# A decoder layer on eight cores: k groups one place later, their second half evacuated by ScalarE, and two norms summed further on GpSimd

**Profile.** How to read it: one execution, slowest core, us unless ns; L and a number is a source line. 1 busy time by engine, 2 the same in 40 slices (tenths; PEclk the granted TensorE clock), 3 DMA queues, 4 the chain that set the end, 5 groups by cost and what they waited for, 6 DMA issues and landing times.

```text
span 3142.0 us, 42848 instructions; the slowest of 8 cores (3133.7 to 3142.0 us)
## 1 busy us (share of the span) xinstructions
PE 3081.2 (98%) x15047; PEld 1448.3 (46%) x15350; DVE 1185.6 (38%) x1880; ACT 950.6 (30%) x1637; POOL 480.5 (15%) x557
## 2 busy tenths in 40 slices
PE   6999999999999999999999999999999999999998
PEld 2544544444444454444444445444444444544443
DVE  2223744522321473541332156363232226536212
ACT  3122532521211253342121136153212114425211
POOL 0012111121201120122110112022120021112002
PEclk9999999999999999999999999999999999999999
DMA  8797343344753634334384455233457344322434
GB/s 169 119 160 126 63 91 118 60 74 79 141 98 65 105 69 84 108 68 86 58 173 73 73 92 108 49 113 62 88 102 145 64 84 89 81 68 55 89 69 105
DMA packets 56784, 292.32 MB, mean 93 GB/s; under 512 B 5632, under 2 KB 11136, under 8 KB 32256
## 3 DMA queue, kind: packets, MB, share of 16 engines
q0 software_dynamic: 39024, 251.35, 44.4%
q1 hardware_dynamic: 17552, 38.21, 3.8%
HBM read 495.78 MB, written 22.02 MB: 165 GB/s over the span
## 4 chain that ended last, share of the span: by engine, by line
PE 95%; DMA 2%; issue 1%; DVE 1%; ACT 1%; DVEq 0%; SPq 0%; ACTq 0%; POOLq 0%
PE psum_all L107 95%; DMA sb_slot<-w_in 1%; DMA sb_slot<-ffn_w 1%; PE psum_all L123 1%; DMA ov_xin<-x 0%; DVE sb_hT L419 0%; DVE sb_xT L419 0%; ACT ov_rawb L388 0%; DVE ov_kT L790 0%; DVE ov_kT L702 0%; ACT ov_zb L775 0%; DVE ov_nmx L1021 0%; ACT ov_rstd L413 0%; ACT ov_rstd L411 0%; ACT ov_uT L692 0%
## 5 line engine op out<-in xcount | busy, mean ns | idle before, releaser
L107 PE MATMUL psum_all<-sb_hT,sb_slot 128*128 128x512 bf16 x7507 | 1678.9, 380 | 29.8 <-DMA sb_slot<-ffn_w 7.7
L107 PEld LDWEIGHTS psum_all<-sb_hT,sb_slot 128*128 128x128 bf16 x7680 | 750.3, 98 | 922.0 <-issue 35.1
L107 PE MATMUL psum_all<-ov_gated,sb_slot 128*128 128x512 bf16 x2760 | 608.7, 379 | 3.6 <-DMA sb_slot<-ffn_w 0.6
L520 DVE TENSOR_TENSOR ov_gated<-psum_all,ov_sl 128x512 bf16<-128x512 f32 x352 | 243.3, 691 | 922.1 <-PE psum_all L107 869.2
L517 ACT ACTIVATE ov_sl<-psum_all 128x512 bf16<-128x512 f32 x352 | 210.2, 597 | 906.1 <-PE psum_all L107 857.7
L107 PEld LDWEIGHTS psum_all<-ov_gated,sb_slot 128*128 128x128 bf16 x2816 | 275.5, 98 | 333.3 <-issue 1.6
L388 ACT ACTIVATE ov_sqt<-sb_xT 128x512 bf16<-128x512 f32 x224 | 140.4, 629 | 545.5 <-DVE sb_xT L541 215.4
L395 POOL TENSOR_TENSOR ov_acc<-ov_acc,ov_sqt 128x512 f32<-128x512 f32 x180 | 212.1, 1178 | 480.1 <-ACT ov_sqt L388 477.4
L135 POOL DMA_DIRECT2D sb_slot<-ffn_w x176 | 95.5, 544 | 1222.0 <-PE psum_all L107 1076.5
L107 PE MATMUL psum_all<-sb_slot,sb_hT 128*128 128x512 bf16 x1002 | 232.1, 379 | 1.6 <-ACT ov_uT L692 0.5
L419 DVE SCALAR_TENSOR_TENSOR sb_hT<-sb_xT,sb_small,ov_rstd 128x512 bf16<-128x512 f32 x192 | 140.8, 792 | 30.2 <-ACT ov_rstd L413 30.2
(11 more groups left out here) (138 smaller groups left out, 1999.5 us busy)
## 6 DMA issues: line engine op xcount, KB each, us to landing
sb_slot<-ffn_w POOLq DMA_DIRECT2D x88, 1024.0 KB, 11.7
sb_slot<-ffn_w POOLq DMA_DIRECT2D x88, 704.0 KB, 7.3
sb_slot<-w_in POOLq DMA_DIRECT2D x40, 1024.0 KB, 13.1
out<-sb_xT SPq DMA_DIRECT2D x14, 1024.0 KB, 16.7
ov_xin<-x SPq DMA_DIRECT2D x12, 1024.0 KB, 13.7
sb_slot<-w_up_a POOLq DMA_DIRECT2D x8, 1024.0 KB, 13.1
sb_slot<-w_mix_out POOLq DMA_DIRECT2D x8, 1024.0 KB, 11.1
sb_slot<-kq_s POOLq DMA_DIRECT2D x8, 1024.0 KB, 5.1
```

What stands on the lines that cost most here:

```text
L107: ("ins", (lambda e, o=o, l=l, r=r, st=st, sp=sp: e.matmul(o, l, r, start=st, stop=sp)), i == n - 1)
L520: S.op("dve", lambda e, b3=b3, slt=slt, j=j, s=s: e.tensor_tensor(out=gated[:, j, sl(s)], in0=b3[:], in1=slt[:], op=ALU.mult), [bb3, slb[0 ...
```

**Starting point.**

| | before |
|---|---|
| time, median of 3 runs | 3143.51 us (3142.95 to 3742.75) |
| profiled execution, its time and span | 3143.91 us, 3142.0 us |
| spans of the eight cores | 3133.7 to 3142.0 us |
| granted TensorE clock, mean of the slowest core | 0.996 |
| TensorE matmuls, busy | 3081.2 us (98%) |
| VectorE, busy | 1185.6 us (38%) |
| ScalarE, busy | 950.6 us (30%) |
| GpSimd, busy | 480.5 us (15%) |
| chain that ended last | TensorE 95%, DMA 2% |

**Reference program.**

```
x = x + 0.5 * swiglu(rmsnorm(x, ffn1_norm), ffn1_w1, ffn1_w3, ffn1_w2)
x = x + hybrid_mixer(rmsnorm(x, mix_norm), ...)      # below
x = x + cross_attention(rmsnorm(x, xa_norm), rmsnorm(mem, mem_norm), ...)
x = x + 0.5 * swiglu(rmsnorm(x, ffn2_norm), ffn2_w1, ffn2_w3, ffn2_w2)
return rmsnorm(x, final_norm)

hybrid_mixer(h):
  q, k, v, r, a_code, u, ga, gb = split_cols(h @ w_in, IN_SIZES)
  log_a = log_sigmoid(a_code @ w_alpha + b_alpha) / 16
  o = rmsnorm(gla_chunked(q * 128**-0.5, k, v, log_a), gla_head_norm) * silu(r)   # 4 heads
  z = (trailing means of u over 2, 4, 8, 16 positions - u) @ pool_mix * pool_scale
  return (sigmoid(ga) * (o @ w_up_a) + sigmoid(gb) * (z @ w_up_b)) @ w_mix_out
rmsnorm(x, g): x * rsqrt(mean(x * x) + 1e-6) * g
```

**Change tried.** Three edits. In chunk 0 of the mixer each k group moves behind the next q group, so that the order is q0 q1 k0 q2 k1 q3 k2 k3 in place of q0 k0 q1 k1 q2 k2 q3 k3; the pooling of m still follows k group m. In chunk 1 the k groups are evacuated by ScalarE and not by VectorE. At the two seams the second chunk's norm adds six of its eight squares on GpSimd, not four, so that its sum takes three matmuls and not five.

```diff
         def k_group(m, s):
             bk, bb = group(wk_, m, s)
-            S.op("dve", lambda e: e.tensor_copy(out=kTt[:, m, sl(s)], in_=bk[:]), [bb], kT_b[s * 4:s * 4 + 4])
+            if s == 0:
+                S.op("dve", lambda e: e.tensor_copy(out=kTt[:, m, sl(s)], in_=bk[:]), [bb], kT_b[s * 4:s * 4 + 4])
+            else:
+                S.op("act", lambda e: e.activation(out=kTt[:, m, sl(s)], in_=bk[:], func=AF.Copy),
+                     [bb], kT_b[s * 4:s * 4 + 4])
...
         a_group(0)
         n1.apply()
+        q_group(0, 0)
         for m in range(4):
-            q_group(m, 0)
+            if m < 3:
+                q_group(m + 1, 0)
             k_group(m, 0)
             pool(m, 0)
...
-        nx1 = xnorm(O_G_XA, 1, bank=4, chain=4)
+        nx1 = xnorm(O_G_XA, 1, bank=4, chain=6)
...
-        nx1 = xnorm(O_G_FFN2, 1, chain=4)
+        nx1 = xnorm(O_G_FFN2, 1, chain=6)
```

**Estimate beforehand.** TensorE, busy 98% of the span, was taken to bound the kernel. Savings of 3.5 (k copy), 3.6 (weights) and 3.5 (matmuls) sum to 10.6 us, less 1.5 us for reappearing waits: 3134.5 us, between 3129.5 and 3142.0.

**After the run.** Change in run time: -0.37%.

| | before | after |
|---|---|---|
| time, median of 10 runs each on the same chip | 3144.70 us (3141.32 to 3742.75) | 3133.23 us (3130.91 to 3763.78) |
| ratio of the times | | 0.9963, 95% interval 0.9951 to 0.9975 |
| spans of the eight cores in the profiled execution | 3133.7 to 3142.0 us | 3125.2 to 3129.7 us |
| matmuls of the program (from the weight loads) | 15350 | 15334 |

The change makes the kernel faster by 11.5 us of the medians. The high ends of both ranges are disturbed executions, which the ratio leaves out.

A forecast was written before the change was run, and what follows sets the result against it.

The forecast's parts named there:

- Bound by TensorE: Whole kernel: TensorE busy 98% of the span, 95% of the chain that ended last; only fewer matmuls or waits shorten it.
- The k copy: Linear-attention loop, all four tiles: TensorE waits 4.3 us for k copies queued on VectorE; moving them to ScalarE saves 3.5 us.
- The weights of the first k group: First k group of a tile: TensorE waits for weights; a q group of 1.73 us in front saves 3.6 us.
- The removed matmuls: Second norm's sum of squares at both seams: 16 matmuls fewer over four tiles save 3.5 us; GpSimd's additions cost nothing.
- The prediction's margin: At the seam: GpSimd's sum of six squares ends by about 544.5, before the matmuls that start at 546.05.
- The reserve of 1.5 us: Whole kernel: 1.5 us taken off the summed saving of 10.6 us for waits that reappear elsewhere.
- 16 ScalarE copies each delaying an exponential: Slower side: 16 copies of 0.60 us on ScalarE could each delay exponentials TensorE needs next, 9.6 us; no separate chance given.

**Why the prediction was right.**

It named 3134.5 us and the kernel took 3133.2 us (ratio 0.9963, interval 0.9951 to 0.9975). The main cause is that TensorE, the engine that bounds this kernel, lost three stretches of about 4 us each, and next to nothing took them back: 4.3 us of waits for a late copy, up to 3.9 us of waits for weights, and 16 matmuls of 0.215 us. Each part alone measured a ratio of 0.9986 or 0.9987; the product of the three is 0.9959, inside the interval of the whole. On core 2, the slowest before, the parts sum to 4.3 + 3.9 + 3.4 = 11.6 us, beside 11.5 us between the medians. In the two profiled executions the four cores that had waited for weights became 11.5 to 16.8 us shorter, the other four, which had only the other two parts to win (7.7 us), 5.3 to 8.0 us. The 16.8 us are core 2's: 3.0 of them lie in the first 38 us, the start of the program, and 2.2 are not explained.

The number is nearer than its working. The prediction forecast 9.0 us less (9.1 us by its own sum) and 11.5 us were measured; the two times agree within 1.3 us partly because the kernel before took 3144.7 us in the median of ten runs and not the 3143.5 us that the prediction started from. That part is luck.

**Bound by TensorE: right.** On core 2 TensorE made up 95% of the chain that ended last before and 97% after, on core 0 96% and 99%. The engines that took on work, GpSimd (480.5 to 510.4 us busy) and ScalarE (950.6 to 958.1 us), show no new wait of TensorE in the trace of the whole change.

**The k copy: the mechanism right, the size too small.** In the kernel before, TensorE waited 1.1 us in each of four tiles for a bank whose k group VectorE had not yet copied. The prediction counted 3.5 of these 4.3 us and left the rest for pushing back what follows on ScalarE. With only the copies moved to ScalarE all 4.3 us went, on all eight cores, and the time fell to 0.9986 (interval 0.9975 to 0.9997). That the place in VectorE's queue was the reason, and not the bank or the exponentials, is shown by the kernel before with the pooling additions ahead of the copy cut: the copies stayed on VectorE, the copy of the group that starts at 336 us began at 338.4 us and not at 340.6 us, and the waits were gone on all eight cores. A gap in ScalarE took the copy: 0.82 us idle at that place before, 0.37 us in front of the copy after. The Trainium skill, page "Perfetto Trace Analysis", section "Matmuls", has independent groups rotate through PSUM banks so that one group's evacuation overlaps the next group's matmuls. The traces agree and add a condition: six banks in rotation did not cover a copy that was queued too late, by 1.1 us.

**The weights of the first k group: right, and the reading of the record too.** TensorE reached the first k group of a tile before the weights of k had landed, and waited 0.3 to 2.1 us in a tile on one core of each pair (0 and 1, 2 and 3, 4 and 5, 6 and 7). The prediction expected a q group of 1.73 us, put in front, to hide all but 0.35 us of the 3.9 us on the profiled core. With the order alone changed no core waited there, not even the 0.35 us, and the ratio was 0.9986 (0.9975 to 0.9997). It also took a wait that the record puts down to VectorE's norm for a wait for weights. That holds: with nothing but the loads of q's and k's weights exchanged, the waits moved to the first q group, under both names, grew to 8.3 to 9.7 us on one core of each pair, and the kernel became slower (1.0028, interval 1.0012 to 1.0044).

**The removed matmuls: right.** 16 matmuls at 0.215 us are 3.4 us, which the prediction rounded to 3.5; with the norms' edit alone the ratio was 0.9987 (0.9974 to 0.9999). GpSimd's longer chain ended 1.2 us before TensorE read it at the first seam, and no core waited for the sum. The prediction's margin, sum ready at 544.5 and matmuls at 546.05, was 1.5 us. It looked at the sum alone: with the norms' edit alone VectorE's norm beside the longer chain was late three times on two cores, and TensorE waited 0.29 us each time. In the trace of the whole change these waits are not there.

**The reserve of 1.5 us for waits that come back elsewhere: hardly needed.** Behind the first tile's first FFN, whose waits differ from core to core before as after, the only waits of TensorE that are new on a core are two of 0.3 us for FFN weights, at the start of the fourth tile on cores 1 and 4. Without it, and with 4.3 for 3.5 us, the same rows give 10.6 + 0.8 = 11.4 us and 3132.1 us from the median the prediction started with, 3143.51 us. The chance it gave to 16 ScalarE copies each delaying an exponential was not borne out on any core.

**The sizes of the parts.** The three intervals are 0.22 to 0.25% wide and each part is about 0.13%, so the ratios alone do not size a part. The spans of the eight cores, averaged over the executions that the ratios use, do. The norms' edit alone shortened both cores of a pair by 3.6 us, and the copies alone both by 5.2 us, 0.9 us more than the waits on record. The order alone shortened the longer core of a pair by 3.4 us; the shorter one took 1.0 us more, which no row here explains. For the longer core that is 12.2 us together, and the whole change shortened it by 11.8 us.

**What to carry to other kernels.**

When one engine is busy 98% of the span, read its wait list, not the busy shares: a wait that repeats with the same length in every tile and on every core is a fault of the schedule. Here it went whole, both with another engine that had a gap there and with a shorter queue ahead of the late copy. Where a group's operand arrives late, put a group in front whose operand is already there, and count on hiding no more than its length (1.73 us here). Read the waits on all cores before trusting the slowest one, and when a record names an engine that had work in flight beside a load, move the load to learn which it was.

**What the runs showed of the hardware.**

The waits for weights fell on one core of each pair (0 and 1, 2 and 3, 4 and 5, 6 and 7) and nearly none on its partner, and which one changed from run to run: cores 0, 2, 4, 6 before; 0, 3, 4, 7 with the norms' edit alone; 0, 3, 5, 7 with the copies alone. In the kernel before, the five w_in loads of the second tile took these times to land on core 0, which waited, and on its partner core 1 (DMA issues: count, KB each, median us to landing):

```profile
sb_slot<-w_in POOLq DMA_DIRECT2D x5, 1024.0 KB, 20.1
```

```profile
sb_slot<-w_in POOLq DMA_DIRECT2D x5, 1024.0 KB, 16.4
```

On all four pairs it was so: 19.8 to 20.5 us on the core that waited, 16.0 to 17.5 us on its partner. What the two share that makes one of them later was not tried.

A GpSimd addition of 128x512 takes a median of 1.15 us over the whole span, but 1.6 to 1.7 us at the seams, where VectorE applies the other chunk's norm at the same time (two reads from SBUF for each output). VectorE's own operations there took 1.70 us for two, against 5.38 us for eight of them where GpSimd rested. The Trainium skill, page "SBUF — State Buffer", section "Who interferes with whom", states that a VectorE instruction with two SBUF inputs contends with a GpSimd instruction that reads SBUF, and calls the ports that they share an exclusive lock. The rows agree that the two lengthen each other, and one of them can take the whole delay: with the norms' edit alone, three additions at the seams took their usual 1.15 us and VectorE's two operations beside each took 2.7 us. Those were the three places where TensorE then waited 0.29 us. With the whole change no such wait was recorded.
